# A causal convolution's taps on VectorE: one chain of whole-row multiply-adds in place of two of half rows

## The chip, the cores and the metric

One core of one Trainium2 chip. The metric is the device time of one execution in microseconds, measured over several runs; the profile is that of one execution on the hardware.

## What is computed

One step of a small decoder trunk of two layers, for a prompt of 1024 tokens and for 8 decode sequences of 4 tokens (32 tokens), width 1024. Layer 0 is a convolution module and a SwiGLU FFN, layer 1 a stick-breaking attention and an FFN. The change touches the convolution module alone:

```
def conformer_conv(h, buf, w_pw1, b_pw1, w_dw, b_dw, ln_g, ln_b, w_pw2, b_pw2):
    a = h @ w_pw1 + b_pw1
    d = a.shape[-1] // 2
    u = a[..., :d] * jax.nn.sigmoid(a[..., d:])
    full = jnp.concatenate([buf.astype(u.dtype), u], axis=1)
    new_buf = full[:, full.shape[1] - (CONV_WIDTH - 1):]
    c = lax.conv_general_dilated(
        full, w_dw[:, None, :].astype(u.dtype), window_strides=(1,), padding='VALID',
        dimension_numbers=('NWC', 'WIO', 'NWC'), feature_group_count=d) + b_dw
    c = jax.nn.silu(layer_norm(c, ln_g, ln_b))
    return c @ w_pw2 + b_pw2, new_buf
```

`CONV_WIDTH` is 31, so each channel is a sum of 31 shifted copies of its own row. For the prompt, `buf` is zero; for the decode sequences it is a given state.

## The kernel before

The residual stream lies in SBUF with channels on the partitions: 8 chunks of 128 channels, each 1056 tokens wide (1024 of the prompt, 32 of decode), cut into three tiles `tg` of 352. Everything is float32. A projection splits each operand into a high and a low part and does three matmuls per 128 x 128 block, so each weight unit of 128 x 1024 that SyncE loads is split by GpSimd first: a cast (`wh`, L533) and a subtraction (`wl`, L535), into a ring of four units. GpSimd waits for `w_done`, which TensorE raises when it is through with an earlier unit; unit u is split when TensorE begins on unit u-3.

The convolution stage runs over the 8 chunks. Each engine has its own program, and only semaphores tie them together; order within an engine is the order of its code:

- TensorE (`conv_chunk`, L1292): for each `tg` the two projections of the chunk, value into bank `A[tg]` and gate into bank `B[tg]` (two weight units a chunk), then the last 7 taps of the chunk (8 in chunk 6, 16 in chunk 7) as matmuls with diagonal matrices into the banks `DN`, L1307. These need the finished gate rows (`Glu.out`). So from one GLU to the next TensorE does the taps of this chunk and the projections of the next one.
- ScalarE (`conv_chunk`, L679): the diagonal matrices (L684), the three sigmoids of the gate (L690), and the first value of the accumulator `cv` from `DN` with the bias (L698).
- VectorE (`glu_rows`, L974): three multiplications by the sigmoid, from `A[tg]` and `sq` into the row buffer (`ub` for even chunks, the memory of `ssq` for odd ones), L983, and a small one for the decode tokens, L989. Then (`conv`, L994) the other 24 taps (23 in chunk 6, 15 in chunk 7): `cv += w * row shifted`, each as two operations of 512 tokens, L1007. Its order is GLU of chunk c+1, then taps of chunk c. Chunks 0 to 5 run in a loop whose wait values come out of registers; chunks 6 and 7 are written out with constants.
- GpSimd: the 16 weight units of the stage (units 7 to 15 fall beside taps of VectorE), then the convolution of the decode tokens in two parts (`decode_conv`, L546): 31 taps for six chunks at once (192 elements) and 31 for the last two (64 elements), each a multiplication (L561) and an addition (L564); then the units of the next projection.

The semaphore `Glu.conv` counts VectorE's taps. Half-tap number 2k+h waits for 2k+h-1 of the chunk's operations, so for the same half's last tap, with the other half between them. The sigmoid tile `sq` has two halves, taken in turn as `tg % 2`, so 0, 1, 0 in each chunk.

After the taps TensorE averages over the channels for the LayerNorm (L1321). Chunk c waits for its taps; chunks 0 and 6 also wait for the two parts of the decode convolution. `ln_centre` (L1022) on VectorE subtracts the mean, and the rest of the LayerNorm, the second projection, the FFN and the attention follow.

Of the kernel before, what the change touches and what calls it, by code (L numbers as in the profile page):

```python
# [23 lines left out]
ALU = mybir.AluOpType  # L24
ACT = mybir.ActivationFunctionType
ds = bass.ds
# [4 lines left out]
SEQ = 1024  # L31
# [9 lines left out]
W = 31  # L41
PAD = W - 1
PE_TAPS = 7
LATE_PE_TAPS = (8, 16)
LOOP_CHUNKS = KC - 2
CONV_OPS = 2 * (W - PE_TAPS)


def pe_taps(c):
    return LATE_PE_TAPS[c - LOOP_CHUNKS] if isinstance(c, int) and c >= LOOP_CHUNKS else PE_TAPS  # L50


def conv_ops_before(c):

    late = range(LOOP_CHUNKS, c) if isinstance(c, int) else ()
    return c * CONV_OPS - 2 * sum(pe_taps(i) - PE_TAPS for i in late)
SLOT = PAD + NQ
RMS_EPS, LN_EPS = 1e-6, 1e-5
RAW, RING = 2, 4
QT = 512  # L60
# [93 lines left out]
def wait_alone(eng, semaphore, value):  # L154

    eng.wait_ge(semaphore, value)
    eng.sem_inc(PASSED[0], 1)
# [11 lines left out]
def build(nc, x_t, params, wstream, conv_state, cache_kt, cache_v, page_table, bias_row, bias_dec,  # L169
# [3 lines left out]
    def sem(name):  # L173
        return ctx.enter_context(nc.semaphore(name))

    def sb(name, shape, dt=F32, stack=None):
        return (stack or ctx).enter_context(nc.sbuf_tensor(name, shape, dt))
# [24 lines left out]
    with ExitStack() as r:  # L202
        cv = sb("cv", [P, KC, T], F32, r)
# [54 lines left out]
    ubs = [ub, ssq]  # L258
# [3 lines left out]
    def diag(k):  # L262
        return diag_memory[k // 8][:, k % 8 * P:(k % 8 + 1) * P]
# [11 lines left out]
    def pcol(name, c):  # L275
        if isinstance(c, int):
            return par[:, off[name] + c:off[name] + c + 1]
        return par[:, ds(c + off[name], 1)]

    def tgs(tg):  # L280
        return slice(tg * TG, (tg + 1) * TG)
# [33 lines left out]
    class Glu:  # L315
        done = sem("glu_done")
        sig = sem("glu_sig")
        out = sem("glu_out")
# [14 lines left out]
        act = sem("ln_act")  # L333
# [3 lines left out]
    class Lin:  # L337

        done = sem("lin_done")
        out = sem("lin_out")  # L340
# [31 lines left out]
    class Att:  # L372
# [11 lines left out]
        a = sem("a_done")  # L384
# [6 lines left out]
    class Dec:  # L391
# [13 lines left out]
        a = sem("dec_a")  # L405
# [224 lines left out]
    def _(act):  # L630
# [48 lines left out]
        def conv_chunk(it, u):  # L679
            c = it * 2 + u  # L680
            taps = pe_taps(c)
            wait_alone(act, Glu.taps, c + 1)
            for k in range(taps):
                mm = act.activation(diag(k), ident[:], ACT.Copy, scale=pcol("w_dw", c * W + (W - taps + k)))  # L684
            mm.then_inc(Glu.diag, 1)
            for tg in range(NTG):
                j = it * (2 * NTG) + (u * NTG + tg)
                act.wait_ge(Glu.done, j + 1)
                wait_alone(act, Glu.out, j + 3)
                act.activation(sq[:, tg % 2], B[tg][:, 0:TG], ACT.Sigmoid, bias=pcol("b_pw1", c + KC))\  # L690
                   .then_inc(Glu.sig, 1)

            wait_alone(act, Glu.out, it * (2 * NTG) + (u * NTG + 3 + NTG))
            act.dma_start(u_tail[ds(c, 1)].rearrange("a p n -> (a p) n"), ubs[u][:, SEQ:SEQ + PAD])\
               .then_inc(Glu.saved[u], 16)
            wait_alone(act, Glu.taps, c + 2)
            for h in range(2):
                ins = act.activation(cv[:, ds(c, 1), h * QT:(h + 1) * QT].rearrange("p a t -> p (a t)"), DN[h][:],  # L698
                                     ACT.Identity, bias=pcol("b_dw", c))
            ins.then_inc(Glu.init, 1)  # L700

        with act.Fori(0, LOOP_CHUNKS // 2) as it:
            conv_chunk(it, 0)
            conv_chunk(it, 1)
        conv_chunk(LOOP_CHUNKS // 2, 0)
        conv_chunk(LOOP_CHUNKS // 2, 1)
        act.dma_start(us_tail, us[:]).then_inc(Glu.dec_saved, 16)
# [218 lines left out]
    def _(v):  # L926
        v.sem_inc(Glu.out, 3)
        v.sem_inc(Glu.conv, 2 * CONV_OPS)
        v.sem_inc(Lin.out, 6)
# [44 lines left out]
        def glu_rows(half, u):  # L974

            c = half * 2 + u
            for tg in range(NTG):
                v.wait_ge(Glu.sig, c * NTG + (tg + 1))
                if tg == 0:
                    v.wait_ge(Glu.saved[u], half * 16 + 16)  # L980
                    v.wait_ge(Glu.conv, c * CONV_OPS + CONV_OPS)
                n = TG if tg < NTG - 1 else PT2
# [11 lines left out]
        def conv(half, u):  # L994

            c = half * 2 + u
            v.wait_ge(Glu.init, c + 1)
            done = conv_ops_before(c) + 2 * CONV_OPS
            for k in range(W - pe_taps(c)):
                tap = par[:, off["w_dw"] + c * W + k:off["w_dw"] + c * W + k + 1] if isinstance(c, int) else \  # L1000
                    par[:, ds(c * W + (off["w_dw"] + k), 1)]
                for h in range(2):
                    out = cv[:, c, h * QT:(h + 1) * QT] if isinstance(c, int) else \
                        cv[:, ds(c, 1), h * QT:(h + 1) * QT].rearrange("p a t -> p (a t)")
                    if k:
                        v.wait_ge(Glu.conv, done + (2 * k + h - 1))
                    v.scalar_tensor_tensor(out=out, in0=ubs[u][:, h * QT + k:h * QT + k + QT], scalar=tap, in1=out,  # L1007
                                           op0=ALU.mult, op1=ALU.add).then_inc(Glu.conv, 1)


        glu_rows(0, 0)
        with v.Fori(0, KC // 2 - 1) as it:
            glu_rows(it, 1)
            conv(it, 0)
            glu_rows(it + 1, 0)
            conv(it, 1)
        glu_rows(KC // 2 - 1, 1)
        conv(KC // 2 - 1, 0)
        conv(KC // 2 - 1, 1)

# [210 lines left out]
        for tg in range(NTG):  # L1231
            v.wait_ge(n_fin.rstd, tg + 1)
            for c in range(KC):
                v.scalar_tensor_tensor(out=x[:, c, tgs(tg)], in0=x[:, c, tgs(tg)], scalar=pcol("g_final", c),  # L1234
                                       in1=rstd[:, tgs(tg)], op0=ALU.mult, op1=ALU.mult).then_inc(n_fin.xg, 1)
# [3 lines left out]
    def _(pe):  # L1239
# [76 lines left out]
        for c in range(KC):  # L1316
            pe.wait_ge(Glu.conv, conv_ops_before(c + 1) + 2 * CONV_OPS)
            if c == 0 or c == DEC_SPLIT:
                pe.wait_ge(Glu.dec, 2 * W if c == 0 else 4 * W)
            for tg in range(NTG):  # L1320
                mm = pe.matmul(A[tg][:, 0:TG], mean_w[:], cv[:, c, tgs(tg)], start=(c == 0), stop=(c == KC - 1))  # L1321
                if c == KC - 1:
                    mm.then_inc(Glu.mean, 1)
# [331 lines left out]
```

## Time and profile before

| | us |
|---|---|
| median of 3 runs | 2943.19 |
| lowest, highest | 2941.42, 2945.58 |
| the profiled execution, its own time | 2938.18 |
| its span, first to last instruction | 2936.5 |
| busy in the span: TensorE | 2756.0 |
| VectorE | 1291.5 |
| GpSimd | 1067.4 |
| ScalarE | 646.2 |

Durations come from the profiled execution, and times of day in it are counted from its first instruction. "Idle before" is how long an engine stood still ahead of an instruction, and the name behind the arrow is what ended that. In the chain of waits "issue" is time in which nothing in the profile is waited for. An instruction's duration ends when its results are written; VectorE may start the next one earlier, and one that is blocked at a port shows the wait as part of its duration. The granted clock of TensorE is given as a share of full speed.

### The profile page before, as it was taken

To read this page: it belongs to the slowest core of one execution; us is meant where nothing else is said; L and a number is where in the kernel's file an instruction comes from. 1 tells how busy PE (TensorE), PEld (TensorE's weight loads), DVE (VectorE), ACT (ScalarE), POOL (GpSimd) and SP (SyncE) were. 2 spreads that over 40 slices of the span, in tenths; PEclk is the share of its full clock that TensorE was granted. 3 is DMA by queue.
4 is the path that set the end of the run, shared out by engine and by line. 5 is a ranking of instruction groups with operands and counts; after the bars stand their busy time and mean duration, and the time that the engine had idled before them with its cause. 6 is when DMAs were issued, how large, how long until landed. Compare 5 with 4: busy or idle time off the path is not lost.

```text
span 2936.5 us, 42757 instructions
## 1 busy us (share of the span) xinstructions
PE 2756.0 (94%) x16800; PEld 2623.8 (89%) x16800; DVE 1291.5 (44%) x2082; ACT 646.2 (22%) x1247; POOL 1067.4 (36%) x758
## 2 busy tenths in 40 slices
PE   4999859999999999998999899999989999999997
PEld 3777528899999999998989899999889999999997
DVE  6599985512222222246115588832432222222226
ACT  4111134310000000013112588821120000000002
POOL 2267952133223322223222466633332223332220
PEclk9999889999999999999999999998799999999999
DMA  3000011011111111113524533342211111111111
GB/s 127 22 22 30 8 37 37 29 58 44 48 46 44 47 47 44 44 44 108 160 79 128 144 105 101 101 151 93 91 55 46 44 44 44 44 51 50 44 44 59
DMA packets 81565, 188.27 MB, mean 64 GB/s; under 512 B 25939, under 2 KB 40659, under 8 KB 81140
## 3 DMA queue, kind: packets, MB, share of 16 engines
q1 hardware_dynamic: 58132, 149.19, 16.2%
q10 hardware_dynamic: 23264, 36.61, 4.1%
q8 instruction: 132, 2.16, 0.3%
q14 instruction: 37, 0.30, 0.0%
HBM read 154.79 MB, written 30.99 MB: 63 GB/s over the span
## 4 chain that ended last, share of the span: by engine, by line
PE 81%; DVE 10%; issue 5%; ACT 3%; ACTq 1%; DVEq 0%; POOL 0%; POOLq 0%
PE bank L1260 51%; PE bank L1368 15%; PE bank L1469 4%; DVE cv L1007 3%; PE bank L1453 2%; DVE xg L952 2%; DVE xl L956 1%; PE bank L1307 1%; PE bank L1537 1%; PE bank L1440 1%; PE bank L1441 1%; PE bank L1499 1%; DVE ssq L942 1%; PE bank L1329 0%; DVE x L1234 0%
## 5 line engine op out<-in xcount | busy, mean ns | idle before, releaser
L1260 PE MATMUL bank<-xh,wh 128*128 128x352 f32 x3456 | 1139.7, 330 | 44.6 <-DVE xl L956 19.0
L1260 PE MATMUL bank<-xh,wl 128*128 128x352 f32 x3456 | 1122.9, 325 | 0.0
L1260 PE MATMUL bank<-xl,wh 128*128 128x352 f32 x3456 | 1122.8, 325 | 0.0
L533 POOL CAST wh<-w_raw 128x1024 fp32r<-128x1024 f32 x180 | 276.5, 1536 | 1525.2 <-PE bank L1260 1315.8
L1260 PEld LDWEIGHTS bank<-xh,wh 128*128 128x128 f32 x3456 | 660.7, 191 | 59.4 <-issue 30.1
L1260 PEld LDWEIGHTS bank<-xl,wh 128*128 128x128 f32 x3456 | 662.2, 192 | 2.1 <-issue 1.9
L1260 PEld LDWEIGHTS bank<-xh,wl 128*128 128x128 f32 x3456 | 661.0, 191 | 0.0
L535 POOL TENSOR_TENSOR wl<-w_raw,wh 128x1024 fp32r<-128x1024 f32 x180 | 436.7, 2426 | 14.4
L1074 DVE TENSOR_TENSOR bank<-bank,sg 128x352 f32<-128x352 f32 x132 | 70.3, 533 | 792.9 <-ACT sg L758 792.9
L1368 PE MATMUL bank<-hh,wh 128*128 128x352 f32 x1056 | 343.9, 326 | 16.4 <-DVE x L1085 13.9
L1368 PE MATMUL bank<-hl,wh 128*128 128x352 f32 x1056 | 339.4, 321 | 0.0
L1368 PE MATMUL bank<-hh,wl 128*128 128x352 f32 x1056 | 339.1, 321 | 0.0
L1085 DVE TENSOR_TENSOR x<-bank,x 128x352 f32<-128x352 f32 x480 | 249.8, 524 | 198.9 <-PE bank L1368 198.9
L758 ACT ACTIVATE sg<-bank 128x352 f32<-128x352 f32 x132 | 61.3, 465 | 1200.3 <-PE bank L1260 1200.3
L1368 PEld LDWEIGHTS bank<-hh,wh 128*128 128x128 f32 x1056 | 198.2, 188 | 24.1 <-DVE x L1085 19.7
L1368 PEld LDWEIGHTS bank<-hl,wh 128*128 128x128 f32 x1056 | 198.5, 188 | 0.2
L1368 PEld LDWEIGHTS bank<-hh,wl 128*128 128x128 f32 x1056 | 198.2, 188 | 0.0
L1469 PE MATMUL bank<-at_sb,v_sb 128*128 128x128 f32 x1152 | 156.5, 279 | 0.4 <-DVE at_sb L1175 0.4
L1469 PEld LDWEIGHTS bank<-at_sb,v_sb 128*128 128x128 f32 x1152 | 142.0, 191 | 5.5 <-DVE at_sb L1175 0.6
L1007 DVE SCALAR_TENSOR_TENSOR cv<-ssq,par,cv 128x512 f32 (+1 forms) x174 | 140.0, 881 | 0.0
L1007 DVE SCALAR_TENSOR_TENSOR cv<-ub,par,cv 128x512 f32 (+1 forms) x190 | 136.7, 794 | 0.0
L645 ACT ACTIVATE sq<-x 128x352 f32<-128x352 f32 x120 | 59.5, 498 | 286.8 <-DVE x L1221 144.1
(154 smaller groups left out, 2534.6 us busy)
## 6 DMA issues: line engine op xcount, KB each, us to landing
w_raw<-wstream SPq DMA_DIRECT2D x196, 512.0 KB, 3.4
k_sb<-k_split SPq DMA_DIRECT2D x16, 512.0 KB, 3.6
kp<-cache_kt SPq DMA_DIRECT2D x16, 512.0 KB, 4.1
vp<-cache_v SPq DMA_DIRECT2D x16, 512.0 KB, 4.7
x<-x_t ACTq DMA_DIRECT2D x3, 1408.0 KB, 12.2
k_t<-stage ACTq DMA_DIRECT2D x8, 528.0 KB, 2.8
y_t<-x ACTq DMA_DIRECT2D x24, 176.0 KB, 2.0
k_split<-stage_h ACTq DMA_DIRECT2D x16, 256.0 KB, 4.6
```

What stands on the lines that cost most here:

```text
L533: pool.tensor_copy(wh[:, slot], w_raw[:, r]).then_inc(w_hi, 1)
L535: pool.tensor_tensor(wl[:, slot], w_raw[:, r], wh[:, slot].bitcast(F32), ALU.subtract)\
L645: act.activation(sq[:, j % 2], tile, ACT.Square).then_inc(n.sq, 1)
L758: act.activation(sg[:, jj % 2], A[jj % 3][:, 0:TG], ACT.Silu).then_inc(f.silu, 1)
L952: v.scalar_tensor_tensor(out=xg[:, j % 3], in0=x[:, c, tgs(tg)], scalar=pcol(g_name, c), in1=rstd[:, tgs(tg)], op0=ALU.mult, op1=ALU.mult) ...
L1007: v.scalar_tensor_tensor(out=out, in0=ubs[u][:, h * QT + k:h * QT + k + QT], scalar=tap, in1=out, op0=ALU.mult, op1=ALU.add).then_inc(Glu. ...
L1074: v.tensor_tensor(hidden, hidden, sg[:, jj % 2], ALU.mult).then_inc(f.mul, 1)
L1085: v.tensor_tensor(x[:, c, tgs(tg)], DN[n % 2][:, 0:TG], x[:, c, tgs(tg)], ALU.add)\
L1260: mm = pe.matmul(out, a[:, slot, w], b[:, k, tgs(tg)], start=(k == 0 and i == 0), stop=(k == KC - 1 and i == 2))
L1368: mm = pe.matmul(DN[n % 2][:, 0:TG], a[:, s + c // 4, w], b[:, 2 * parity + kk, tgs(tg)], start=first, stop=(kk == 1 and i == 2))
L1453: mm = pe.transpose(TB[g % 2][:, cols], s_sb[g % NZ][:, cols], ident[:])
L1469: mm = pe.matmul(out, v_sb[:, seg.low + b, DH * e:DH * e + P], at_sb[:, g % AT_TILES, seg.off + b * P:seg.off + (b + 1) * P], start=(g % P ...
```

## The change

A tap becomes one operation over all 1024 tokens, and waits for the tap before it; the counts of `Glu.conv` halve. The second and the third sigmoid of a chunk no longer wait for the GLU just before them, but for the one before that, which is the last reader of their half of `sq`; the first one's wait stays, since the third tile of the chunk before used the same half.

```diff
-CONV_OPS = 2 * (W - PE_TAPS)
+CONV_OPS = W - PE_TAPS
...
-    return c * CONV_OPS - 2 * sum(pe_taps(i) - PE_TAPS for i in late)
+    return c * CONV_OPS - sum(pe_taps(i) - PE_TAPS for i in late)
...
                 act.wait_ge(Glu.done, j + 1)
-                wait_alone(act, Glu.out, j + 3)
+                wait_alone(act, Glu.out, j + (3 if tg == 0 else 2))
                 act.activation(sq[:, tg % 2], B[tg][:, 0:TG], ACT.Sigmoid, bias=pcol("b_pw1", c + KC))\
                    .then_inc(Glu.sig, 1)
...
-                for h in range(2):
-                    out = cv[:, c, h * QT:(h + 1) * QT] if isinstance(c, int) else \
-                        cv[:, ds(c, 1), h * QT:(h + 1) * QT].rearrange("p a t -> p (a t)")
-                    if k:
-                        v.wait_ge(Glu.conv, done + (2 * k + h - 1))
-                    v.scalar_tensor_tensor(out=out, in0=ubs[u][:, h * QT + k:h * QT + k + QT], scalar=tap, in1=out,
-                                           op0=ALU.mult, op1=ALU.add).then_inc(Glu.conv, 1)
+                out = cv[:, c, 0:SEQ] if isinstance(c, int) else \
+                    cv[:, ds(c, 1), 0:SEQ].rearrange("p a t -> p (a t)")
+                if k:
+                    v.wait_ge(Glu.conv, done + k)
+                v.scalar_tensor_tensor(out=out, in0=ubs[u][:, k:k + SEQ], scalar=tap, in1=out,
+                                       op0=ALU.mult, op1=ALU.add).then_inc(Glu.conv, 1)
```

On VectorE, at the start of a block of taps in the loop, the order before is this (`ISA` and `REGISTER_ALU` are the sequencer's own instructions; `conv_step` is the semaphore `Glu.conv`):

```order
L1007 ISA [waits conv_init]
L1007 REGISTER_ALU
L1007 SCALAR_TENSOR_TENSOR cv<-ub,par,cv 128x512
L1007 ISA
L1007 SCALAR_TENSOR_TENSOR cv<-ub,par,cv 128x512
L1006 ISA
L1007 ISA [waits conv_step]
L1007 SCALAR_TENSOR_TENSOR cv<-ub,par,cv 128x512
L1006 REGISTER_ALU
L1007 SCALAR_TENSOR_TENSOR cv<-ub,par,cv 128x512 [waits conv_step]
```

And this with the change:

```order
L1006 ISA [waits conv_init]
L1006 REGISTER_ALU
L1006 SCALAR_TENSOR_TENSOR cv<-ub,par,cv 128x1024
L1005 ISA
L1006 ISA [waits conv_step]
L1006 SCALAR_TENSOR_TENSOR cv<-ub,par,cv 128x1024
L1005 REGISTER_ALU
L1006 ISA [waits conv_step]
```

Where two operations stood, the second with its wait inside it, one is left, and each has the sequencer's wait for the one before it ahead of itself. In chunks 6 and 7 the wait lies inside the operation, before as after.

## Rows read from the trace of the kernel before

**Rows 1.** stretch 109.6 to 410.8: us, each engine's busy us (instructions), TensorE clock, DMA share, GB/s

```profile
109.60:410.80 301.20, 261.65 (x1142) 193.41 (x1142) 287.43 (x389) 39.43 (x88) 223.66 (x149) 0.94 0.08 24
```

**Rows 2.** VectorE's timeline: start us, us, engine, line, out<-in, count [idle before <-releaser]

```profile
412.39 6.99 DVE L1025 TENSOR_TENSOR cv<-cv,bank 128x352 f32<-128x352 f32 x16 [1.63 <-PE bank L1321]
```

**Rows 3.** VectorE's timeline of the taps, chunks 0, 1, 4, 5 and 7

```profile
109.64 34.82 DVE L1007 SCALAR_TENSOR_TENSOR cv<-ub,par,cv 128x512 f32 x48
...
147.85 31.89 DVE L1007 SCALAR_TENSOR_TENSOR cv<-ssq,par,cv 128x512 f32 x48
...
260.09 34.73 DVE L1007 SCALAR_TENSOR_TENSOR cv<-ub,par,cv 128x512 f32 x48
...
298.16 46.60 DVE L1007 SCALAR_TENSOR_TENSOR cv<-ssq,par,cv 128x512 f32 x48
...
383.04 27.72 DVE L1007 SCALAR_TENSOR_TENSOR cv<-ssq,par,cv 128x512 f32<-128x512 f32 x30
```

**Rows 4.** VectorE's timeline, single half-taps: alone, beside GpSimd's subtraction, cast, wide, narrow operation

```profile
130.47 0.74 DVE L1007 SCALAR_TENSOR_TENSOR cv<-ub,par,cv 128x512 f32 x1
...
402.31 2.82 DVE L1007 SCALAR_TENSOR_TENSOR cv<-ssq,par,cv 128x512 f32<-128x512 f32 x1
...
405.06 1.52 DVE L1007 SCALAR_TENSOR_TENSOR cv<-ssq,par,cv 128x512 f32<-128x512 f32 x1
...
352.95 1.07 DVE L1007 SCALAR_TENSOR_TENSOR cv<-ub,par,cv 128x512 f32<-128x512 f32 x1
...
353.95 1.00 DVE L1007 SCALAR_TENSOR_TENSOR cv<-ub,par,cv 128x512 f32<-128x512 f32 x1
...
358.71 0.78 DVE L1007 SCALAR_TENSOR_TENSOR cv<-ub,par,cv 128x512 f32<-128x512 f32 x1
```

**Rows 5.** GpSimd's timeline: two casts and a subtraction of the weight units

```profile
162.06 18.59 POOL L533 CAST wh<-w_raw 128x1024 fp32r<-128x1024 f32 x1 [14.27 <-PE bank L1260]
...
184.19 2.35 POOL L535 TENSOR_TENSOR wl<-w_raw,wh 128x1024 fp32r<-128x1024 f32 x1
...
260.00 1.03 POOL L533 CAST wh<-w_raw 128x1024 fp32r<-128x1024 f32 x1
```

**Rows 6.** TensorE's timeline: the taps of chunks 0 and 1

```profile
70.31 14.98 PE L1307 MATMUL bank<-ub,xg 128*128 128x512 f32 x28 [4.64 <-DVE us L989]
...
109.87 12.26 PE L1307 MATMUL bank<-ssq,xg 128*128 128x512 f32 x28 [1.65 <-DVE us L989]
```

**Rows 7.** chain that ended last, in order of time: start us, us, what (projections)

```profile
161.73 22.96 PE bank L1260 x144
```

**Rows 8.** timelines of VectorE and ScalarE in one GLU

```profile
256.85 0.58 DVE L983 SCALAR_TENSOR_TENSOR ssq<-bank,par,sq 128x352 f32<-128x352 f32 x1 [0.15 <-DVE cv L1007]
...
258.16 0.58 DVE L983 SCALAR_TENSOR_TENSOR ssq<-bank,par,sq 128x352 f32<-128x352 f32 x1 [0.73 <-ACT sq L690]
...
257.58 0.56 ACT L690 ACTIVATE sq<-bank,par 128x352 f32<-128x352 f32 x1 [13.63 <-DVE ssq L983]
```

**Rows 9.** chain in order of time, between the last tap and the GLU

```profile
255.99 0.72 DVE cv L1007
...
256.74 0.06 DVEq L983
```

**Rows 10.** stretch 70 to 86, columns as in the first group

```profile
70.00:86.00 16.00, 15.69 (x34) 7.34 (x35) 0.16 (x2) 0.47 (x1) 0.38 (x1) 0.82 0.01 1
```

**Rows 11.** GpSimd's timeline: a wide operation of the decode convolution, VectorE in the GLU

```profile
346.38 0.59 POOL L564 TENSOR_TENSOR cv<-q_dec,cv 128x192 f32<-128x192 f32 x1
```

**Rows 12.** ScalarE's timeline: it starts from the taps of chunk 7 on TensorE

```profile
378.11 0.69 ACT L698 ACTIVATE cv<-bank,par 128x512 f32<-128x512 f32 x1 [30.68 <-PE bank L1307]
```

**Rows 13.** TensorE's timeline: the means over chunks 6 and 7

```profile
399.88 3.79 PE L1321 MATMUL bank<-cv,mean_w 128*128 128x352 f32 x6 [11.24 <-POOL cv L564]
410.82 3.46 PE L1321 MATMUL bank<-cv,mean_w 128*128 128x352 f32 x6 [7.15 <-DVE cv L1007]
```

**Rows 14.** GpSimd's timeline: the fourth unit after the decode convolution

```profile
447.78 1.04 POOL L533 CAST wh<-w_raw 128x1024 fp32r<-128x1024 f32 x1 [34.81 <-PE bank L1260]
```

## The prediction

> **What bounds the kernel now.** I read first the stretches with the busy time of each engine [rows 1], then VectorE's timeline of the convolution stage, and then what stands between its pieces. From 109.6 to 410.8 us VectorE is busy 287.4 of 301.2 us, TensorE 261.7, GpSimd 223.7: here the eight blocks of taps follow each other on VectorE, and the changed lines lie in this stretch, but for the first gate. What follows (LayerNorm, FFN, attention) starts when its means are there and is not touched; so the end moves as the first centring moves, at 412.39 us [rows 2].
>
> The taps don't all cost the same [rows 3]. Undisturbed, 48 half-taps take 31.89 us (chunk 1), 0.664 each, although a single one lasts 0.74 [rows 4]: the next starts before the last has ended, since a half-tap waits for the one before the last. Chunk 5 takes 46.60 us: there GpSimd computes the decode convolution, and the two engines take turns. Chunk 1 had a GpSimd cast waiting from 162.06 to its end, 18.59 us for work of 1.03 us [rows 5]. Rows of both kinds together say: an unbroken chain on VectorE keeps GpSimd out, a broken one lets it in after each operation.
>
> TensorE is near the bound too. Between two GLUs it does its own taps, 12.26 us, and the next projections, 22.96 us [rows 6, 7], 35.5 us with the start, against 38.2 and 38.1 us from one chunk's taps to the next (109.64 to 147.85, 260.09 to 298.16).
>
> **The change part by part.**
>
> *The tap.* One operation of 1024 in place of two of 512. The parts of a duration are in rows: 0.74 for 512, so 0.53 of it at one element in 1.04 ns (the slope to the 0.58 of the 352-wide GLU row [rows 8] is about that) and 0.21 fixed; 1024 is then 1.28 us, an estimate. But now each tap waits for the very tap before it, through a register value: the order shows a wait instruction and then the operation. The same pair stands between the last tap and the GLU: 256.71 to 256.85, a pause of 0.15 us [rows 8, 9]. The other bounds: no pause at all, the next starting 0.08 early as now (1.20 a tap), or 0.03, as where VectorE waits for ScalarE with the wait inside the operation (258.14 to 258.16 [rows 8]). I take 0.15 in the loop, because it is the same pair of instructions, and 0.03 in the two last chunks, whose waits are constants inside the operation. A loop tap is 1.43 us against 1.33 (2 x 0.664); 24 of them, with no wait before the first, 34.2 us against 31.9. The last two chunks cost 1.31 a tap, no loss.
>
> The Trainium skill, "VectorE: DVE Perf Modes", section "The DRAIN you can't avoid", says that a semaphore after each of eight copies cost nothing over one after the last, and advises to lower the number of operations, not of semaphores. By that rule a tap would be 1.20 us and the change a gain. The trace doesn't agree for a wait on a register value: 0.15 us [rows 8].
>
> *The gate.* Today a sigmoid waits for all of the chunk before and for its forerunner's GLU: 0.73 us of idle before the second GLU, and as much before the third [rows 8]. From the last tap's end (256.71) to the first tap (260.09) 3.38 us pass [rows 3, 9]. With its own tile to wait for, the second sigmoid lies under the taps, and only the third follows the first GLU: 1.30 us less (0.73 + 0.58), 2.1. The first gate, before any tap, wins the same, so chunk 0's taps start at 108.33 instead of 109.64.
>
> *GpSimd's weight splits.* A cast alone takes 1.03 us, a subtraction 2.35 [rows 5]; where both engines take turns a half-tap behind a cast lasts 1.52 and behind a subtraction 2.82 [rows 4], 0.78 and 2.08 over 0.74. In the new chain the next tap asks 0.23 us later (0.15 after the end, not 0.08 before), so 0.55 and 1.85 are left, 2.4 us a unit. Two units come per chunk in chunks 0 to 3, about 12.8 us after the taps' start (TensorE's taps are done and its projections begin) and again 19.2 us later (five sixths of the projections); one in chunk 4. Today most of this lies in the GLU's pauses: chunk 1 to chunk 4 show only 0 to 2.8 us of it. A full chunk is then 34.2 + 4.8 + 2.1 = 41.1 us against 37.7 on average (109.64 to 298.16, five chunks).
>
> *What gives back.* With 41.1 us TensorE is done after 35.5 and waits 5.6. After 4.64 us of waiting its taps took 14.98 us and not 12.26, and the granted clock was 0.82 over that stretch, part of it at 1.2 GHz [rows 6, 10]. The second unit then comes 2.7 us later, and its subtraction falls behind the last tap, where VectorE reads PSUM: 1.85 us less, 39.2. TensorE then waits under 2 us and keeps its clock. I let the two alternate: 2 x 41.1 + 2 x 39.2 = 160.6, chunk 4 starts at 268.9 (now 260.09).
>
> *The decode convolution.* It starts when unit 15 is split, 17.9 us later (12.8 until TensorE starts, 0.7 until the port is free, 1.0 for the cast, 1.1 for a tap between, 2.3 for the subtraction), 286.8. 62 operations of 192 and 62 of 64 elements stand in it. One goes in per tap, since each tap now frees the way and each asks again before GpSimd is back. Behind the wide ones a half-tap lasts 1.00 to 1.07 [rows 4], so 0.30 longer, less 0.23: 0.07 a tap; in the last two chunks, with the shorter pause, 0.19. Behind the narrow ones 0.78 [rows 4], hidden. So chunk 4 still has 13 taps: it ends at 268.9 + 34.2 + 2.4 + 0.9 = 306.4, chunk 5 runs from 308.5 to 344.4 (35.9, now 46.60), chunk 6 from 346.5 with 19 taps at 1.50 and 4 at 1.31 to 380.2, chunk 7 with 15 taps to 399.9. TensorE's taps of chunk 7, which end 29.8 us after the GLU today (378.11 [rows 12]), are there before 380. **VectorE is done 10.9 us earlier** than now (383.04 + 27.72 = 410.76 [rows 3]).
>
> *What is late next.* GpSimd. By then it has done 13 + 24 + 23 + 15 operations beside the taps and 6 in the two GLUs (0.59 each alone [rows 11]): 81 of 124, and 43 narrow ones are left. Today its end (TensorE starts on it at 399.88 [rows 13]) lies 11 us ahead of VectorE's; now it is last. The price of a narrow one alone isn't in the trace: from above it is the wide one's (0.59), from below a third of that (0.2); the wide ones and the 1024-wide subtraction (2.35) give 2.1 ns an element and 0.18 fixed, so 0.32, which I take: 13.8 us, to 413.7. Then TensorE does the means of chunk 6 (3.46 us, which today lie in a pause before VectorE's end) and of chunk 7, 1.6 us to the first centring [rows 2, 13]: 418.9 against 412.39, **+6.5 us**. GpSimd's next three units follow at 414 instead of 400, and are done some 11 us later; TensorE starts on them at 447.8, when the fourth's cast, 34.81 us idle, is let go [rows 14]: cover enough.
>
> Sum: 2938.18 + 6.5 = 2944.7 for the profiled execution. That one lies 5.0 under the median of the runs, 2943.19; against the median the forecast is 2949.7.
>
> **Rivals.**
>
> *The chained wait is free (faster).* A tap costs 1.20, 28.8 us a chunk, and TensorE sets the pace, 35.5 and 1.4 for the last sigmoid and GLU: chunk 4 starts at 256, the decode convolution at 285 in VectorE's pause, 13 operations go alone, the taps end at 384 and GpSimd at 398; with 5.1 for the means 403, **-9 us, 2934**. It decides if the pause is below about 0.05. Against it stands the 0.15 of [rows 8]. The section of the Trainium skill named above speaks for it.
>
> *The narrow operations fit twice into a pause (no change).* If add and next multiply go in together in chunks 6 and 7, some 20 more are done by 400, the tail is 7 us, and the means come at 412: **0 us, 2943**. The pause there is 0.2 us, the two need 0.3, which speaks against it; a tail price of 0.2 would give +1.
>
> *No give-back (slower).* If TensorE's clock stays up or the second subtraction always meets a tap, four chunks of 41.1: **+10 us, 2953**; with a pause of 0.20, +16.
>
> *Hidden anyway:* TensorE's 35.5 would have to be the longer side; with 34.2 + 2.1 and any split it isn't, so this gets no chance of its own.
>
> **Numbers.** Forecast 0.50 (own range +3 to +10), no change 0.22, faster 0.14, no give-back 0.14. 0.2% is 5.9 us, about what a measurement of this kernel tells from none. Of the forecast's half some 0.15 lies under that line. So faster 0.12, same 0.39, slower 0.49. The range 2937 to 2957 leaves out most of the faster rival and the longest pauses.
>
> **What would show it.** Taps of 1024 with about 1.28 us each and 1.43 from start to start; a cast no longer waiting 18 us; chunk starts 39 to 41 us apart; chunk 5 near 36 us; GpSimd's last add after VectorE's last tap, and TensorE waiting for it before the means. Wrong would be taps starting before their forerunner's end, or VectorE ending last.

## The result, and the profile after

The changed kernel takes 2948.3 us (median of 20 runs, 2943.1 to 2955.55), the kernel before 2942.76 (20 runs beside them). The ratio is 1.0019, with an interval of 1.0011 to 1.0026: some 5.5 us slower. That is clear of 1, but just under the 0.2% (5.9 us) that the prediction takes for what a measurement tells from none. Forecast were 2949.7 us. One of the executions below, of the control in experiment 3, took 3491.77 us at a mean clock of 0.739, and its ratio leaves that one out.

The two profiled executions lie further apart than the medians: 2949.37 against 2938.18, 11.2 us. The execution profiled before was 4.6 under its median, the one after 1.1 above. From the start of the second projection on (447.02 us before, 455.49 after) no instruction was changed, yet that part lasts 2489.5 us in the trace of before, 2492.2 in this one, and 2490.1 to 2496.4 in those of the eight runs below. The start of the stage moves too: in the seven traces with the new sigmoid wait the first tap starts between 105.35 and 109.04 us. So I read the convolution stage from the single traces, and take the size of the effect from the medians.

VectorE's timeline of the changed kernel (start us, us, engine, line, out<-in, count [idle before <-what ended it]): chunk 0, the GLU behind it, and the stage's end.

```profile
107.34 1.28 DVE L1006 SCALAR_TENSOR_TENSOR cv<-ub,par,cv 128x1024 f32 x1
108.77 1.28 DVE L1006 SCALAR_TENSOR_TENSOR cv<-ub,par,cv 128x1024 f32 x1 [0.15 <-DVE cv L1006]
...
120.22 2.07 DVE L1006 SCALAR_TENSOR_TENSOR cv<-ub,par,cv 128x1024 f32 x1
122.43 3.20 DVE L1006 SCALAR_TENSOR_TENSOR cv<-ub,par,cv 128x1024 f32 x1
125.78 1.28 DVE L1006 SCALAR_TENSOR_TENSOR cv<-ub,par,cv 128x1024 f32 x1
...
139.00 7.98 DVE L1006 SCALAR_TENSOR_TENSOR cv<-ub,par,cv 128x1024 f32 x4 [0.50 <-DVE cv L1006]
147.13 1.08 DVE L983 SCALAR_TENSOR_TENSOR ub<-bank,par,sq 128x352 f32<-128x352 f32 x2 [0.15 <-DVE cv L1006]
148.43 0.55 DVE L983 SCALAR_TENSOR_TENSOR ub<-bank,par,sq 128x320 f32<-128x320 f32 x1 [0.22 <-ACT sq L690]
...
149.06 1.27 DVE L1006 SCALAR_TENSOR_TENSOR cv<-ssq,par,cv 128x1024 f32 x1
...
383.68 19.83 DVE L1006 SCALAR_TENSOR_TENSOR cv<-ssq,par,cv 128x1024 f32<-128x1024 f32 x15
...
422.19 6.99 DVE L1024 TENSOR_TENSOR cv<-cv,bank 128x352 f32<-128x352 f32 x16 [18.67 <-PE bank L1320]
```

A tap lasts 1.28 us and the next one starts 1.43 after it (107.34 to 108.77), where two half-taps took 1.33 [rows 3]. The first and second GLU operations run on without a wait, and the third waits 0.22, where the second waited 0.73 [rows 8] and the third 0.71: from the last tap's end (146.98) to the next first tap 2.08 us, before 3.38. VectorE's last tap ends at 383.68 + 19.83 = 403.51, 7.2 us earlier than before [rows 3]; the first centring starts at 422.19, 9.8 us later [rows 2]. In between VectorE stands still for 18.67 us.

GpSimd's timeline of the changed kernel: the two weight units beside chunk 0, those of two later chunks, the start of the decode convolution, and its tail.

```profile
120.17 1.04 POOL L533 CAST wh<-w_raw 128x1024 fp32r<-128x1024 f32 x1 [14.20 <-PE bank L1259]
121.29 3.26 POOL L535 TENSOR_TENSOR wl<-w_raw,wh 128x1024 fp32r<-128x1024 f32 x1
139.29 1.89 POOL L533 CAST wh<-w_raw 128x1024 fp32r<-128x1024 f32 x1 [14.74 <-PE bank L1259]
...
183.83 1.56 POOL L533 CAST wh<-w_raw 128x1024 fp32r<-128x1024 f32 x1 [14.73 <-PE bank L1259]
185.47 3.22 POOL L535 TENSOR_TENSOR wl<-w_raw,wh 128x1024 fp32r<-128x1024 f32 x1
...
263.89 1.33 POOL L533 CAST wh<-w_raw 128x1024 fp32r<-128x1024 f32 x1 [14.95 <-PE bank L1259]
265.30 3.23 POOL L535 TENSOR_TENSOR wl<-w_raw,wh 128x1024 fp32r<-128x1024 f32 x1
...
291.80 1.51 POOL L561 TENSOR_TENSOR q_dec<-us,par 128x192 f32<-128x192 f32 x1
...
403.76 0.32 POOL L564 TENSOR_TENSOR cv<-q_dec,cv 128x64 f32<-128x64 f32 x1
404.03 0.29 POOL L561 TENSOR_TENSOR q_dec<-us,par 128x64 f32<-128x64 f32 x1
...
417.44 0.32 POOL L564 TENSOR_TENSOR cv<-q_dec,cv 128x64 f32<-128x64 f32 x1
```

No cast waits 18 us any more [rows 5]: each is through in 1.04 to 1.89 us, since VectorE's chain is open between any two taps. For that VectorE pays: the tap behind a cast lasts 2.07 and the one behind a subtraction 3.20. When the last tap is done, one operation of the decode convolution is at its end and 43 are left; they take until 417.76, with VectorE standing still, 0.65 us a pair.

The stretches from one chunk's first tap to the next one's (us, then busy us of TensorE, its weight loads, VectorE, ScalarE, GpSimd with the number of instructions, then TensorE's granted clock, DMA share, GB/s); the last one reaches to the first centring.

```profile
107.34:149.06 41.72, 35.20 (x172) 28.22 (x172) 37.64 (x30) 7.66 (x14) 9.40 (x4) 0.95 0.11 38
149.06:188.73 39.67, 38.03 (x172) 29.30 (x172) 35.76 (x29) 4.97 (x12) 9.09 (x4) 0.93 0.04 14
188.73:230.24 41.51, 35.20 (x172) 28.22 (x172) 37.66 (x29) 7.66 (x14) 9.20 (x4) 0.96 0.12 39
230.24:271.69 41.45, 36.92 (x172) 29.09 (x172) 37.72 (x29) 4.97 (x12) 8.86 (x4) 0.95 0.08 26
271.69:311.49 39.80, 38.15 (x172) 29.29 (x172) 35.97 (x29) 5.26 (x13) 23.39 (x17) 0.92 0.04 14
311.49:350.00 38.51, 36.92 (x176) 28.97 (x176) 34.29 (x29) 7.62 (x21) 37.41 (x29) 1.00 0.01 1
350.00:383.68 33.68, 32.52 (x81) 15.16 (x82) 32.90 (x24) 1.26 (x2) 32.74 (x24) 1.00 0.08 34
383.68:422.19 38.51, 10.37 (x30) 6.36 (x29) 19.34 (x16) 0.00 (x0) 36.10 (x63) 0.65 0.00 0
```

The same 172 matmuls keep TensorE busy for 35.20 us in chunks 0 and 2, and for 38.03, 36.92 and 38.15 in chunks 1, 3 and 4: there part of them ran at 1.2 GHz, as the granted clock behind the start of chunks 1 and 2 shows (us, TensorE's busy us, granted clock, DMA share, GB/s).

```profile
149.00:164.00 15.00, 14.71 (x29) 0.80 0.01 1
188.70:202.00 13.30, 13.04 (x34) 1.00 0.14 41
```

TensorE's timeline says what it did before: it had waited for the GLU, 6.51, 6.31 and 4.53 us ahead of chunks 1, 3 and 4, and 1.65 us ahead of chunk 2.

```profile
149.29 2.04 PE L1306 MATMUL bank<-ub,xg 128*128 128x512 f32 x2 [6.51 <-DVE us L989]
...
188.96 2.38 PE L1306 MATMUL bank<-ssq,xg 128*128 128x512 f32 x5 [1.65 <-DVE us L989]
...
230.47 2.05 PE L1306 MATMUL bank<-ub,xg 128*128 128x512 f32 x2 [6.31 <-DVE us L989]
...
271.92 2.90 PE L1306 MATMUL bank<-ssq,xg 128*128 128x512 f32 x3 [4.53 <-DVE us L989]
...
417.90 5.44 PE L1320 MATMUL bank<-cv,mean_w 128*128 128x352 f32 x12 [28.14 <-POOL cv L564]
```

The last row is the new end of the stage: the means wait 28.14 us for GpSimd's last addition. Before, they waited for VectorE's last tap [rows 13].

### The profile page after: what moved, and what is told of

It reads as the page before. It is cut to its first block, busy times and chain, and to the rows that moved or that the text cites. A ratio compares the mean times of both kernels' runs of the same rounds, so it can differ in the third digit from the quotient of the medians.

```text
span 2947.7 us, 42428 instructions
## 1 busy us (share of the span) xinstructions
PE 2756.3 (94%) x16800; PEld 2625.4 (89%) x16800; DVE 1277.7 (43%) x1900; ACT 645.6 (22%) x1247; POOL 1012.3 (34%) x758
## 4 chain that ended last, share of the span: by engine, by line
PE 80%; DVE 10%; POOL 4%; ACT 3%; issue 2%; ACTq 1%; DVEq 0%; POOLq 0%
PE bank L1259 50%; PE bank L1367 15%; PE bank L1468 4%; DVE cv L1006 4%; PE bank L1452 2%; POOL cv L564 2%; POOL q_dec L561 2%; PE bank L1306 2%; DVE xg L952 1%; DVE xl L956 1%; PE bank L1536 1%; PE bank L1439 1%; PE bank L1440 1%; PE bank L1498 1%; DVE ssq L942 1%
## 5 line engine op out<-in xcount | busy, mean ns | idle before, releaser
L533 POOL CAST wh<-w_raw 128x1024 fp32r<-128x1024 f32 x180 | 191.5, 1064 | 1590.7 <-PE bank L1259 1380.3
L535 POOL TENSOR_TENSOR wl<-w_raw,wh 128x1024 fp32r<-128x1024 f32 x180 | 442.8, 2460 | 14.4
L1367 PE MATMUL bank<-hh,wh 128*128 128x352 f32 x1056 | 343.8, 326 | 16.4 <-DVE x L1084 13.8
L1367 PEld LDWEIGHTS bank<-hh,wh 128*128 128x128 f32 x1056 | 198.2, 188 | 24.2 <-DVE x L1084 19.7
L1006 DVE SCALAR_TENSOR_TENSOR cv<-ub,par,cv 128x1024 f32 (+1 forms) x95 | 139.1, 1465 | 11.4 <-DVE cv L1006 2.0
L1006 DVE SCALAR_TENSOR_TENSOR cv<-ssq,par,cv 128x1024 f32 (+1 forms) x87 | 122.0, 1402 | 10.5 <-DVE cv L1006 0.9
```

Of the source, the lines that this page charges most:

```text
L533: pool.tensor_copy(wh[:, slot], w_raw[:, r]).then_inc(w_hi, 1)
L535: pool.tensor_tensor(wl[:, slot], w_raw[:, r], wh[:, slot].bitcast(F32), ALU.subtract)\
L1006: v.scalar_tensor_tensor(out=out, in0=ubs[u][:, k:k + SEQ], scalar=tap, in1=out, op0=ALU.mult, op1=ALU.add).then_inc(Glu.conv, 1)
L1367: mm = pe.matmul(DN[n % 2][:, 0:TG], a[:, s + c // 4, w], b[:, 2 * parity + kk, tgs(tg)], start=first, stop=(kk == 1 and i == 2))
```

## The experiments

The kernel before ran 23 times beside the first four (median 2942.61 us) and 19 times beside the other four (2942.55). Times of day are from each kernel's profile. Differences in us are those of the medians; a ratio with its interval is not exactly that of the two medians (0.9965 in experiment 6, where the medians give 0.9956), so read a difference as good to some 3 us.

**1. The sigmoid's wait alone.**

```diff
-                wait_alone(act, Glu.out, j + 3)
+                wait_alone(act, Glu.out, j + (3 if tg == 0 else 2))
```

> Half-row taps as before, only the sigmoid's wait is changed. Theory (the gate is worth 1.30 us in each GLU that VectorE sets, and TensorE's 36.9 us are the floor of a chunk): chunk starts 36.9 to 37 us apart in chunks 1 to 3, no pause before the second GLU operation, VectorE's last tap near 402 and the first centring near 404 instead of 412.4; about 8 us faster than before (ratio 0.997). Rival (the sigmoids are hidden, since TensorE is the later one in most chunks): within 2 us of before.

2931.84 us, ratio 0.9966 (0.9953 to 0.9979), 10.8 us faster. VectorE's timeline of it:

```profile
143.32 1.08 DVE L983 SCALAR_TENSOR_TENSOR ub<-bank,par,sq 128x352 f32<-128x352 f32 x2 [0.15 <-DVE cv L1007]
...
145.26 32.93 DVE L1007 SCALAR_TENSOR_TENSOR cv<-ssq,par,cv 128x512 f32 x48
...
256.31 35.81 DVE L1007 SCALAR_TENSOR_TENSOR cv<-ub,par,cv 128x512 f32 x48
...
379.20 22.22 DVE L1007 SCALAR_TENSOR_TENSOR cv<-ssq,par,cv 128x512 f32<-128x512 f32 x30
...
403.21 6.99 DVE L1025 TENSOR_TENSOR cv<-cv,bank 128x352 f32<-128x352 f32 x16 [1.78 <-PE bank L1321]
```

The first centring comes 9.2 us earlier than before. It is not 1.3 us at each of eight gates: at chunk 4's start only 3.8 us are won (256.31 for 260.09 [rows 3]), since the weight splits that lay in the gate's pause now hold up taps: chunk 1's last 32.93 us for 31.89, chunk 4's 35.81 for 34.73 [rows 3]. Another 5.5 come in chunk 7, 22.22 us for 27.72 [rows 3]: VectorE is done before GpSimd reaches most of the splits of the next projection, which in the kernel before fell beside the last taps [rows 4].

**2. The taps alone**: the changed kernel with the sigmoid's wait as before (`j + 3`).

> Whole-row taps, the sigmoid waits as before. Theory (each tap's pause of 0.15 us and the splits that now fall between taps cost more than the wider operation saves, and only the gate paid for a part): the GLU takes 3.4 us again, chunks 41 to 43 us, the first centring 6 to 10 us later than with the whole change; 2954 to 2958 us, 12 to 15 above before. Rival (the taps are neutral, the gate is hidden): the same as the whole change within 2 us.

2959.72 us, ratio 1.0051 (1.0038 to 1.0064), 17.1 us slower, a little over what was expected. The cycles from chunk to chunk are 43.03, 40.57, 42.81, 42.45, the decode convolution ends at 423.9, and the first centring starts at 429.06. The parts add up: -10.8 + 17.1 = 6.3 against the 5.5 measured together.

**3. The means of the third tile last.** Only the third tile holds decode tokens. So the means of tiles 0 and 1, and of their squares, are taken without waiting for the decode convolution, and those of tile 2 behind them.

```diff
-            if c == 0 or c == DEC_SPLIT:
-                pe.wait_ge(Glu.dec, 2 * W if c == 0 else 4 * W)
-            for tg in range(NTG):
+            for tg in range(2):
...
+            if tg == 2:
+                pe.wait_ge(Glu.dec, 4 * W)
+                for c in range(KC):
+                    mm = pe.matmul(A[2][:, 0:TG], mean_w[:], cv[:, c, tgs(2)], start=(c == 0), stop=(c == KC - 1))
+                mm.then_inc(Glu.mean, 1)
```

> The whole change, and TensorE takes the means of the third token tile, the only one that holds decode tokens, after the squares of the first two, so that tiles 0 and 1 no longer wait for GpSimd's decode convolution. Theory (GpSimd's tail of 14 us after VectorE's last tap, and the means behind it, are on the path): the first centring comes 1.6 us after VectorE's last tap, near 405 instead of 422, and the kernel is 14 to 17 us faster than the whole change, some 10 faster than before. Rival (the decode tail is covered later in the LayerNorm, whose third tile needs it anyway): within 3 us of the whole change.

2936.7 us, ratio to before 0.9987 (0.9975 to 1.0), 11.6 us under the changed kernel (9.4 by the two ratios; 14 to 17 were expected). The wait for GpSimd is what ended the stage. VectorE's timeline of it shows the early centring and what is given back:

```profile
402.54 6.99 DVE L1024 TENSOR_TENSOR cv<-cv,bank 128x352 f32<-128x352 f32 x16 [1.63 <-PE bank L1318]
417.67 3.56 DVE L1032 TENSOR_TENSOR cv<-cv,rstd 128x352 f32<-128x352 f32 x2 [8.13 <-ACT rstd L724]
...
422.86 2.66 DVE L1036 TENSOR_TENSOR xl<-xg,xh 128x352 fp32r<-128x352 f32 x1
425.44 0.51 DVE L1032 TENSOR_TENSOR cv<-cv,rstd 128x352 f32<-128x352 f32 x1
```

Centring starts 19.7 us earlier than in the changed kernel, 2.0 of which this trace has at its first tap already, before the edit can act. The second projection starts only 14.6 earlier (440.90 for 455.49): GpSimd's next three splits, free at 413.80, now run beside the LayerNorm's scaling, where an operation of 0.51 us lasts 2.66 behind a subtraction.

The same edit on the kernel before is the control:

> The kernel before, with TensorE's means of the third tile (the only ones that hold decode tokens) taken last, so that only they wait for the decode convolution. Theory (in the kernel before VectorE's last tap ends last and the decode convolution is hidden): no change, within 2 us of before, first centring at 412 to 413. Rival (TensorE's order of the means has a price or a gain of its own, which would spoil the reading of the same edit on the changed kernel): over 4 us from before, either way.

2942.61 us, ratio 1.0002 (0.9992 to 1.0012). There the decode convolution was hidden, and no price of the order of the means is seen.

**4. VectorE's loop written out**, so that every wait is a constant.

```diff
-        with v.Fori(0, KC // 2 - 1) as it:
+        for it in range(KC // 2 - 1):
```

> The whole change with VectorE's loop over the chunks written out, so that the waits are constants inside the operations and no longer a wait of the sequencer on a register value. Theory (the pause of 0.15 us is the price of that separate wait): taps 1.32 us from start to start instead of 1.43, 2.7 us less a chunk, chunk 5 starts near 297 instead of 311, the first centring near 407 to 410; 12 to 15 us faster than the whole change. Rival (the pause is the price of any wait for the tap before): taps 1.43 us apart, within 2 us of the whole change.

2936.65 us, ratio to before 0.9979 (0.9968 to 0.999), 11.7 under the changed kernel, just short of the 12 to 15 expected. VectorE's timeline of it, three undisturbed taps, two chunks and a GLU between:

```profile
108.86 3.92 DVE L1006 SCALAR_TENSOR_TENSOR cv<-ub,par,cv 128x1024 f32<-128x1024 f32 x3
...
145.92 34.52 DVE L1006 SCALAR_TENSOR_TENSOR cv<-ssq,par,cv 128x1024 f32<-128x1024 f32 x24
...
183.83 0.55 DVE L983 SCALAR_TENSOR_TENSOR ssq<-bank,par,sq 128x320 f32<-128x320 f32 x1 [2.18 <-ACT sq L690]
...
184.46 34.98 DVE L1006 SCALAR_TENSOR_TENSOR cv<-ub,par,cv 128x1024 f32<-128x1024 f32 x24
```

Three taps take 3.92 us, so a pause between is (3.92 - 3 x 1.28) / 2 = 0.04 and not 0.15; chunk 0 has 35.00 us of taps, 39.64 in the changed kernel. Some 2.5 of these 4.6 us are the 23 pauses; for the most of the rest, the chunk's second subtraction now comes behind the last tap (142.86), no longer among the taps. In every second chunk of this trace TensorE takes part of that back, as the stretches of chunks 0 to 3 show (columns as above):

```profile
108.86:145.92 37.06, 35.20 (x172) 28.21 (x172) 35.88 (x30) 7.66 (x14) 9.53 (x4) 1.00 0.09 28
145.92:184.46 38.54, 36.89 (x172) 28.79 (x172) 35.41 (x30) 4.97 (x12) 8.63 (x5) 0.96 0.09 28
184.46:221.49 37.03, 35.20 (x172) 28.21 (x172) 35.85 (x29) 7.66 (x14) 9.49 (x4) 1.00 0.09 29
221.49:260.26 38.77, 37.12 (x172) 29.04 (x172) 35.40 (x29) 4.97 (x12) 8.42 (x5) 0.96 0.10 28
```

VectorE needs about 37 us a chunk, TensorE 35.2; in every second chunk TensorE needs 36.9 or 37.1 at a mean clock of 0.96, having waited 1.86 us before the first of them, and the third sigmoid waits for it (2.18 us ahead of the GLU operation). Writing the loop out removes the separate wait and the register arithmetic in the loop together; which of the two makes the pause isn't told apart.

**5. Both: the loop written out and the late means.**

> The changed kernel with VectorE's loop written out (constant waits) and the means of the third tile last. Theory (two separate prices: the pause of the register wait, 11.7 us alone, and the wait for the decode convolution, 11.6 us alone): VectorE's last tap near 392 and the first centring near 394, some 5 us of that given back in the LayerNorm where its operations meet GpSimd's splits; in all 15 to 20 us faster than before, 20 to 25 faster than the changed kernel. Rival (the two are one and the same 11.6 us, since VectorE then ends at the same time as TensorE's taps or GpSimd's splits): 4 to 9 us faster than before, as with either alone.

2922.58 us, ratio to before 0.9935 (0.9919 to 0.9951), 20.0 faster than before and 25.7 than the changed kernel. The last tap ends at 389.2, the first centring starts at 390.80. The two prices are separate, as far as the runs tell (11.6 + 11.7 = 23.3; by the ratios 24.7 against 9.4 + 11.8).

**6. A mixture**: half rows in chunks 0 to 4, whole rows with constant waits in 5 to 7, the new sigmoid wait, the late means. The loop ends with chunk 3, and the rest is written out.

```diff
+WIDE_FROM = KC - 3
...
+                if isinstance(c, int) and c >= WIDE_FROM:
+                    if k:
+                        v.wait_ge(Glu.conv, done + 2 * k)
+                    v.scalar_tensor_tensor(out=cv[:, c, 0:SEQ], in0=ubs[u][:, k:k + SEQ], scalar=tap,
+                                           in1=cv[:, c, 0:SEQ], op0=ALU.mult, op1=ALU.add).then_inc(Glu.conv, 2)
+                    continue
...
```

> A version that keeps two half-row operations a tap where GpSimd only splits weights (chunks 0 to 4), takes whole rows with constant waits beside the decode convolution (chunks 5 to 7), and has the new sigmoid wait and the late means. Theory (a broken chain is worth its price only where GpSimd has much to do): chunk 5 near 36 us (47.3 with half rows and the new sigmoid wait), VectorE's last tap near 386, first centring at 384 to 390, decode convolution to 400 to 406, 5 us given back in the LayerNorm, 18 to 26 us faster than before. Rival (GpSimd's splits after the late decode convolution, not the LayerNorm, then set the second projection's start): under 14 us faster.

2929.73 us, ratio 0.9965 (0.995 to 0.998), 12.8 faster, where 18 to 26 were expected: the size of the rival. Chunk 5 takes 36.90 us as expected and the centring starts at 392.08, little later than expected; but the decode convolution ends at 410.25. GpSimd's timeline says why: the last unit's cast waits for the end of chunk 4's unbroken chain.

```profile
269.80 23.91 POOL L534 CAST wh<-w_raw 128x1024 fp32r<-128x1024 f32 x1 [7.35 <-PE bank L1271]
293.79 2.35 POOL L536 TENSOR_TENSOR wl<-w_raw,wh 128x1024 fp32r<-128x1024 f32 x1
296.09 1.50 POOL L562 TENSOR_TENSOR q_dec<-us,par 128x192 f32<-128x192 f32 x1
```

In experiment 5 the same three stand like this:

```profile
269.73 1.24 POOL L533 CAST wh<-w_raw 128x1024 fp32r<-128x1024 f32 x1 [12.66 <-PE bank L1259]
271.05 3.25 POOL L535 TENSOR_TENSOR wl<-w_raw,wh 128x1024 fp32r<-128x1024 f32 x1
274.26 1.50 POOL L561 TENSOR_TENSOR q_dec<-us,par 128x192 f32<-128x192 f32 x1
```

22 us later at the start, 9 us later at the end (410.25 for 401.5). The next splits then run at 410.77 to 422.2, in the middle of the LayerNorm's scaling, which takes 19.0 us on VectorE (407.95 to 426.98) against 10.8 in the changed kernel (436.80 to 447.57) and 14.5 in experiment 5 (406.09 to 420.61). So it was the LayerNorm that gave it back, by GpSimd's lateness; the rival had named the splits themselves as what is waited for.

**7. The same with whole rows from chunk 4.**

> The version before this one with whole rows from chunk 4 on, where GpSimd's last weight unit and the first decode operations lie. Theory: decode convolution starts 8 to 15 us earlier (its unit's subtraction no longer waits for the end of chunk 4's chain) and ends near 392 to 398; VectorE's end within 3 us of the version with chunks 5 to 7; time within 4 us of it, on the fast side. Rival (chunk 4 costs more with whole rows than the earlier start is worth): 3 us or more slower than that version.

2928.19 us, ratio 0.9956 (0.9942 to 0.9971), 1.5 faster than with chunks 5 to 7, which the runs don't tell from none. The decode convolution starts at 274.06 as expected, but ends at 401.5 (392 to 398 expected), and VectorE's last tap at 396.7, 6.2 us later than with chunks 5 to 7, not within 3. Chunk 4 now takes 40.93 us, because a unit that chunk 3's unbroken chain had kept out (its cast stood for 23.34 us) falls into it as well.

## Why the prediction was right, and where it was off

*The tap.* Right: 1.28 us, and the register wait's pause of 0.15, taken from the pair of instructions ahead of the GLU. Experiment 4 shows that the pause belongs to the register-valued wait of the loop: with a constant inside the operation it is 0.04, and the kernel 11.7 us faster. The rival that the chained wait is free falls with this: here a dependent operation starts 0.04 or 0.15 us after its forerunner's end, an independent one 0.08 before it [rows 3, 4]. The Trainium skill, "VectorE: DVE Perf Modes", section "The DRAIN you can't avoid", says of eight copies that a semaphore after each cost nothing extra. It doesn't say that a copy waited for the one before it, and for operations that do the traces here don't agree.

*The gate.* Right in size: 2.08 us from the last tap to the first, 2.1 forecast.

*The splits.* A unit was put at 2.4 us. In chunk 0 the first costs 120.22 to 125.78, less two taps of 1.43: 2.7; with the second and a pause of 0.50 before one tap (139.00), 0.35 over the usual, a chunk costs 41.72 and 41.51, 41.1 forecast.

*What gives back.* This is the step that was mis-sized: "I let the two alternate", 160.6 us for chunks 0 to 3. Measured were 164.35. The mechanism is there in chunk 1: TensorE, after 6.51 us of waiting, is late, the cast comes at 183.83, 34.8 us after the chunk's start, and the subtraction runs under the GLU, 39.67. In chunk 3 TensorE lost less (36.92 us busy, 38.03 in chunk 1), the cast came 33.65 us after the start, and the subtraction at 265.30 still met a tap: 41.45. One tap's length decided it. The alternation itself is no mistake: in the trace of experiment 3, with the same loop on VectorE, TensorE is busy 37.82 and 38.05 us in chunks 1 and 3, and the cycles are 41.74, 39.47, 41.52 and 39.70, 162.4 in all. In the changed kernel's trace only one of the two chunks gave back, and the other cycles were dearer than forecast, so that the sum is that of the rival *No give-back* (4 x 41.1 = 164.4), though TensorE's clock did fall. That TensorE keeps its clock after a wait under 2 us held here (1.65 us, chunk 2), but not always in experiments 4 and 5 (lost after 1.84 to 1.86). So chunk 4 started at 271.69 and not at 268.9, though chunk 0 began 1.0 earlier than forecast.

*The decode convolution and the end.* Chunk 4's taps on TensorE ran partly at 1.2 GHz, and its first operation came at 291.80, 5 us later than forecast. Then the terms held: chunk 5's taps 35.9 us (35.9), chunk 6's 33.8 (33.7), chunk 7's 19.8 (19.7), 43 narrow operations and the end of one in 14.2 us (43 in 13.8), 4.4 us from there to the centring (5.2). The centring came 9.8 us later than before; 6.5 were forecast, and of the 3.3 between 2.8 are there at chunk 4's start already. That the medians lie 5.5 us apart and not 9.8 is within the 7 us by which single traces differ in code that no edit touches. By its trace the stage stands at the rival's +10, by the runs (3.2 to 7.7 us, from the interval of the ratio) at the forecast's +6.5. So that the median came within 1.4 us of the forecast is partly luck.

*What is late next.* Right: GpSimd, not VectorE. Experiment 3 takes that wait away and gets 11.6 us. *Cover enough* for the next three splits was right too, in the changed kernel; it is gone as soon as the LayerNorm starts earlier (experiments 3 and 6).

Where the gain of fewer, longer operations went: VectorE's taps end 7.2 us earlier, but the chain of dependent taps loses 0.10 us a tap to the register wait (1.43 for 1.33), lets the splits in at 2.4 to 2.7 us each, and leaves the decode convolution to end alone.

## What to carry to other kernels

Before you replace two interleaved chains by one with longer operations, look at how the wait between dependent operations is coded: a constant inside the instruction cost 0.04 us here, a register value with an instruction of its own 0.15, and writing the loop out for that was worth 11.7 us over some 140 taps. Where the operations of one engine hold up another's, cost a change for both: an unbroken chain starves the other one, and what that one does late is met again downstream. And when the engine that was last has become faster, ask which results really need the one that is last now: here only one tile of three did.

## What the runs showed of the hardware that was not expected

- TensorE lost clock after quite short waits for the GLU, but not after every one: in experiment 4 chunk 1's 172 matmuls took 36.89 us after 1.86 us of waiting, with a granted clock of 0.71 in the first 5.85 us. In experiment 5, with the same loop, a wait of 1.85 ahead of chunk 2 cost as much (36.90 us), while 1.84 ahead of chunk 1 and 1.89 ahead of chunk 4 cost nothing (35.20 each). In experiment 1 waits of 1.92 and 2.69 left the clock of the next 5 to 6 us at 1.00. So a VectorE that is only a little slower than TensorE can cost TensorE's clock, and then waits for it; the length of the wait alone doesn't decide, and what does stays open.
- An unbroken chain on VectorE keeps GpSimd out although GpSimd asked first: in experiment 6 a cast that began to ask at 269.80 stood 23.91 us, through some 34 half-taps of chunk 4 (23 us by 0.664), all of them begun after it had asked. A pause of 0.04 us between taps is enough to let it in: in experiment 5 the cast took 1.24 us. The Trainium skill, "SBUF — State Buffer", section "Who interferes with whom", gives the shared ports to whichever engine issues first, for the whole instruction (said there of VectorE's two-port modes). For single operations that agrees (the tap behind a subtraction lasts 3.20 us), for operations that overlap it doesn't: it looks as if the port was never free between them, though no row shows the port itself.
- In the loop one tap of every even chunk has a longer pause before it, always the 21st: 0.50 us in chunk 0, 0.27 in chunks 2 and 4, in three traces. With the loop written out it is gone. Its cause stays open.
